# A hybrid decoder layer on eight cores: from the fourth block of queries on, two slots of three PSUM banks for scores and two banks for sums

## The chip, the cores and the metric

One Trainium2 chip, all 8 cores; each core computes one element of the batch, with no exchange between cores. The metric is the time of the slowest core in microseconds (us), median over runs of the whole program. ScalarE is ACT in the profile, VectorE DVE, GpSimd POOL, TensorE PE (its weight loads PEld) and SyncE SP.

## The reference, cut to what matters

The layer has an attention with three branches beside a gated convolution, an output projection, and a SwiGLU feed-forward part with a causal width-3 convolution. S = 4096 positions, D = 1024, 8 query heads of 64 columns in 2 groups with a shared key and value. What the change touches is the attention and the output projection:

```
s = einsum(q, k) * 0.125 - slope * dist          # three branches, each with its own keys, values, mask
o_c = softmax(s_c) @ vc      # C: compressed keys, 255 of them; its probabilities summed over a group
imp = p_c.sum(heads) @ overlap                   # give each block of 64 keys an importance
idx = top_k(where(forced, 1e4, where(valid, imp, -1)), 16)
o_s = softmax(s_s over the 16 chosen blocks) @ v_s        # S: selected keys
o_w = softmax(s_w over the last 512 keys) @ v_w           # W: window
attn = g0 * o_c + g1 * o_s + g2 * o_w
x = x + gate1 * (concat(norm(attn), norm(conv)) @ w_out)
```

## The kernel before, in words

The program has three parts: projections (to about 510 us), attention with the output projection woven in (to 1422 us), and the feed-forward part. The attention runs over 8 blocks of 512 queries (`tb` 0 to 7; "the fourth block" is block 3). A unit is one head of one branch in one block: W, S or C. `units` gives their order: the eight W of a block, then its S, and after each S the C of the same head of the next block (none in block 7).

Scores lie transposed, keys on partitions, 512 queries wide: one tile of 128 keys fills one PSUM bank of 2 KB. A W unit has 5 banks (from block 1 on), an S unit of block tb 4 tb full banks for the keys before the block and three for those on the diagonal, the last only 256 columns wide, a C unit 1 or 2. Masks on the diagonal are added by matmuls with a unit matrix. `plan` (L102) puts consecutive banks into packs of two (`SLOTB`); a bank narrower than 512 ends its pack. Each pack p uses one of two slots in turn:

- `scores(p)` on TensorE (L859) waits until the exponentials of pack p - 2 are done (L861), and fills the slot;
- ScalarE takes the exponential of the whole pack in one instruction into `PT` in SBUF (L991), three buffers in turn;
- `weighted(p)` on TensorE (L897) multiplies the probabilities with the values, and a column of ones gives the softmax sum; the results of a unit collect in one of 4 sum banks (`NSUM`, 128 queries x 65 or 128 columns four times, L913, L916).

TensorE's order is written out at L968 to L978: wait for the exponentials of p, `scores(p + 2)`, the fills due at p, `weighted(p)`. Fills are pieces of other work that use a sum bank too: B (a group's selection mask, 4 transposes), M (the normalized attention output of a group, transposed by 8 transposes; M0 and M1), X (a 128 x 512 piece of the output projection of the block before, 8 matmuls, cut into parts over the packs of a unit, L954) and T (transposes for the feed-forward part).

Sum banks are taken in rotation; who takes one waits on `s_rel` until VectorE has read its last user (L905, L924). VectorE works through the list `ten`, the order in which units and fills end. For a W or S unit: reciprocal of the sum (L1032), times gate (L1034), times the 256 results into `m_tmp` (L1038), which frees the bank; GpSimd adds `m_tmp` to `acc` (L1097). For a C unit: maximum, reciprocal, times gate (L1019 to L1023), the importances (L1027) and the result (L1029), which frees the bank. For X: times gate row into `mf_tmpo` (L1061), which GpSimd adds to the rows of x (L1115). For B: 2048 mask columns into `qS` (L1044). M: a copy (L1056). Besides, at fixed places of `ten` after the fourth and the eighth head: the squares' reduction (L1066), the selection of 16 blocks (`select`, 4 x max, replace, max, compare, L1000 to L1006), and the multiply that normalizes a group (L1069), which waits for GpSimd's power (L1122).

## Time and profile before

| | us |
|---|---|
| median of 3 runs | 2467.4 (2467.3 to 2469.6) |
| the profiled execution | 2473.7 |
| its slowest core (5), first to last instruction | 2472.1 |
| the other cores | 2439.0 to 2471.7 |
| TensorE, ScalarE, VectorE, GpSimd busy | 2192.4, 1256.1, 1184.8, 716.8 |
| attention of blocks 3 to 7, first exponential to last | 665.8 |

The profile is of the slowest core. The first five stretches of rows 1 are blocks 3 to 7, each with its W phase, the sixth is the W phase of block 7. A busy time counts the instructions of an engine, not its waits; a share over the whole span mixes three parts with different limits, so the rows that matter are those of the attention alone. TensorE's records overlap, as its matmuls are pipelined: the time from one start to the next is the price of one in a row, and the "mean ns" of a record is longer. In the timeline, "0.59 ... x2" are two matmuls from the first's start to the second's end, and the bracket behind a row is the idle time ahead of it with what ended it.

### The profile page before, as it was taken

To read this page: it belongs to the slowest core of one execution; us is meant where nothing else is said; L and a number is where in the kernel's file an instruction comes from. 1 tells how busy PE (TensorE), PEld (TensorE's weight loads), DVE (VectorE), ACT (ScalarE), POOL (GpSimd) and SP (SyncE) were. 2 spreads that over 40 slices of the span, in tenths; PEclk is the share of its full clock that TensorE was granted. 3 is DMA by queue.
4 is the path that set the end of the run, shared out by engine and by line. 5 is a ranking of instruction groups with operands and counts; after the bars stand their busy time and mean duration, and the time that the engine had idled before them with its cause. 6 is when DMAs were issued, how large, how long until landed. Compare 5 with 4: busy or idle time off the path is not lost. (4 is left out here: it accounts for less than half of the span.)

```text
span 2472.1 us, 55093 instructions; the slowest of 8 cores (2439.0 to 2472.1 us)
## 1 busy us (share of the span) xinstructions
PE 2192.4 (89%) x18771; PEld 1445.8 (58%) x18771; DVE 1184.8 (48%) x2733; ACT 1256.1 (51%) x1942; POOL 716.8 (29%) x642
## 2 busy tenths in 40 slices
PE   7899988977858888888888888999999999999998
PEld 7444444545535555555555556666666666666665
DVE  0376656445735444334331144555555555555554
ACT  1355544446648888888898922233323233333222
POOL 0543883034534323222221232111111111111111
PEclk9999999969979999999999999999999999999999
DMA  7941434338757212102040143000000000000000
GB/s 227 201 141 61 174 133 94 87 79 129 127 107 164 60 61 56 44 27 70 22 154 19 61 166 142 35 35 35 31 29 29 35 29 26 34 35 35 35 18 35
DMA packets 62779, 190.68 MB, mean 77 GB/s; under 512 B 10384, under 2 KB 34328, under 8 KB 59352
## 3 DMA queue, kind: packets, MB, share of 16 engines
q1 hardware_dynamic: 53168, 138.40, 16.6%
q0 software_dynamic: 9344, 48.77, 10.6%
q8 instruction: 162, 2.65, 0.4%
q14 instruction: 105, 0.86, 0.1%
HBM read 172.99 MB, written 61.60 MB: 95 GB/s over the span
## 5 line engine op out<-in xcount | busy, mean ns | idle before, releaser
L991 ACT ACTIVATE m_PT<-m_slot 128x1024 bf16<-128x1024 f32 (+2 forms) x768 | 723.4, 977 | 186.7 <-PE m_slot L890 63.7
L1326 ACT ACTIVATE f_A<-f_ring,pv 128x256 f32<-128x256 f32 x352 | 167.4, 475 | 723.5 <-PE f_ring L1291 723.5
L1370 DVE SCALAR_TENSOR_TENSOR f_t<-f_ring,pv,f_A 128x256 f32<-128x256 f32 x352 | 170.1, 483 | 453.5 <-ACT f_A L1326 453.5
L884 PE MATMUL m_slot<-m_qS,arena_k 128*128 128x512 bf16 (+3 forms) x1152 | 332.6, 363 | 61.3 <-ACT m_PT L991 47.0
L916 PEld LDWEIGHTS m_sum<-arena_w,m_PT 128*128 128x128 bf16 x5424 | 258.5, 99 | 137.7 <-issue 24.4
L916 PE MATMUL m_sum<-arena_w,m_PT 128*128 128x65 bf16 x5424 | 290.5, 195 | 18.2 <-DVE m_tmp L1038 13.0
L1097 POOL TENSOR_TENSOR mf_x1t<-mf_x1t,m_tmp 128x256 f32<-128x256 f32 x128 | 92.6, 724 | 346.5 <-DVE m_tmp L1038 346.4
L1372 DVE SCALAR_TENSOR_TENSOR f_t<-f_ring,pv,f_t 128x256 f32<-128x256 f32 x352 | 170.3, 484 | 38.9 <-DVE f_t L1370 2.8
L1413 POOL TENSOR_TENSOR mf_x1t<-mf_x1t,mf_tmpo 128x512 f32<-128x512 f32 x22 | 27.6, 1274 | 546.6 <-DVE mf_tmpo L1351 546.6
L423 PE MATMUL p_big<-p_hT,arena_q 128*128 128x512 bf16 x768 | 175.5, 379 | 0.0
L954 PE MATMUL m_sum<-mf_arena_t 128*128 128x512 bf16 x448 | 154.9, 387 | 23.1 <-DMA mf_arena_t<-mixc_scratch 21.5
L1379 DVE TENSOR_TENSOR f_act<-f_ring,f_t 128x256 bf16<-128x256 f32 x352 | 146.1, 415 | 1.4 <-ACT f_t L1329 0.4
L1329 ACT ACTIVATE f_t<-f_t 128x256 f32<-128x256 f32 x352 | 143.6, 408 | 1.0 <-DVE f_t L1372 1.0
L884 PEld LDWEIGHTS m_slot<-m_qS,arena_k 128*128 128x128 bf16 x1152 | 83.7, 97 | 96.3 <-issue 79.3
L1032 DVE RECIPROCAL m_rw<-m_sum 128x4 f32<-128x4 f32 x128 | 22.9, 179 | 229.1 <-PE m_sum L916 228.6
L1255 PE MATMUL f_down<-mf_arena_t,f_act 128*128 128x512 bf16 x512 | 130.7, 379 | 0.0
L1115 POOL TENSOR_TENSOR mf_arena_t<-mf_arena_t,mf_tmpo 128x512 f32<-128x512 f32 x56 | 71.0, 1268 | 205.7 <-DVE mf_tmpo L1061 205.3
L423 PE MATMUL p_big<-p_hT,arena_k 128*128 128x512 bf16 x512 | 123.2, 388 | 3.3 <-DVE p_nst L613 1.7
L1061 DVE TENSOR_TENSOR mf_tmpo<-m_sum,g1row 128x512 f32<-128x512 f32 x56 | 38.6, 690 | 180.7 <-PE m_sum L954 180.3
L423 PEld LDWEIGHTS p_big<-p_hT,arena_q 128*128 128x128 bf16 x768 | 74.5, 98 | 84.9 <-issue 1.1
L890 PE MATMUL m_slot<-arena_x,ident_bf 128*128 128x128 bf16 x512 | 102.9, 229 | 0.0
L716 POOL TENSOR_SCALAR p_adt<-p_wr,p_siluc 128x512 f32<-128x512 f32 x56 | 93.4, 1668 | 9.5 <-POOL p_ada L718 8.2
(266 smaller groups left out, 3982.4 us busy)
## 6 DMA issues: line engine op xcount, KB each, us to landing
p_wr<-w_ada POOLq DMA_DIRECT2D x8, 2304.0 KB, 12.4
w_ffn_scratch<-w_ffn POOLq DMA_DIRECT2D x22, 768.0 KB, 11.4
arena_x<-x SPq DMA_DIRECT2D x32, 512.0 KB, 7.7
mf_arena_t<-x SPq DMA_DIRECT2D x32, 512.0 KB, 10.6
out<-mf_arena_t SPq DMA_DIRECT2D x32, 512.0 KB, 2.7
mf_x1t<-out SPq DMA_DIRECT2D x11, 1024.0 KB, 4.9
out<-mf_x1t SPq DMA_DIRECT2D x11, 1024.0 KB, 4.0
p_wr<-w_ada SPq DMA_DIRECT2D x4, 2048.0 KB, 12.6
```

The costliest lines, as they stand in the source:

```text
L423: m = E.matmul(out=out, lhsT=w[:, kc, c0:c0 + 128], rhs=h[:, kc, :], start=(kc == 0), stop=(kc == 7))
L884: m = E.matmul(out=o, lhsT=ksT[:, g, kt * 128:(kt + 1) * 128], rhs=qS[:, h, c0:c1], start=(i == 0), stop=not dg, skip_group_check=True)
L890: m = E.matmul(out=o[:, 0:128], lhsT=ident_bf[:], rhs=Ldiag[:], start=False, stop=True, skip_group_check=True)
L916: m = E.matmul(out=sm[:, s * 128:s * 128 + 65], lhsT=lt, rhs=V[:, kt, 0 if kind == "S" else 1, g, :], start=st_, stop=sp, skip_group_check ...
L954: m = E.matmul(out=o[:], lhsT=lt, rhs=wout[:, kc, hf * 512:(hf + 1) * 512], start=(kc == 0), stop=(kc == 7), skip_group_check=True)
L991: E.activation(out=PT[p % 3][:, 0:n], in_=slot[p % len(SLOTB)][:, 0:n], func=AF.Exp).then_inc(s_exp, 1)
L1255: m = E.matmul(out=down[i][:], lhsT=act[k % NA][:, (i // 2) * 128:(i // 2 + 1) * 128], rhs=wd(c, i % 2), start=(c == 0), stop=(c == NFF - 1))
L1326: E.activation(out=A0[k % 3][:], in_=ring[place["G", fb, c] % 4][:, 0:TBF], func=AF.Identity, scale=fw(0, c)).then_inc(s_A, 1)
L1329: E.activation(out=tt[(k - 1) % 3][:], in_=tt[(k - 1) % 3][:], func=AF.Silu).then_inc(s_silu, 1)
L1370: E.scalar_tensor_tensor(out=tt[k % 3][:], in0=G[:, 1:TBF + 1], scalar=fw(1, c), in1=A0[k % 3][:], op0=ALU.mult, op1=ALU.add).then_inc(s_t ...
L1372: E.scalar_tensor_tensor(out=tt[k % 3][:], in0=G[:, 2:TBF + 2], scalar=fw(2, c), in1=tt[k % 3][:], op0=ALU.mult, op1=ALU.add).then_inc(s_t ...
L1379: E.tensor_tensor(out=act[(k - 1) % NA][:], in0=ring[place["U", fp, cp] % 4][:, 0:TBF], in1=tt[(k - 1) % 3][:], op=ALU.mult).then_inc(s_ac ...
```

## The change

From block 3 on (`TB_LATE`) packs have three banks, and the two slots take banks 0 to 5; two banks (6 and 7) are left for sums and fills. Before that all is as it was. The first two packs of the new layout (`late`) wait until both old slots are through and the old sum banks are read. A sum bank is no longer taken in rotation but as the one that has been free longest. The list of places for X is new: in blocks 3 to 6 one X a head (before, two in some heads and none in the first), its parts from the third pack of the unit on; in block 7 none in the last two heads, where T and M come one head later.

For W and S units of the new layout VectorE first copies the bank (`so`, 4 x 65 columns), which frees it, and works on from the copy; for B it copies 64 x 512 (`bm`), which frees the bank, and adds from the copy. GpSimd waits for these on a semaphore of their own (`s_tmp`), and the scores of S wait for the mask rows on `s_qm`. C, X, M and T are handled as before. Buffers move into space that is free at the time.

```diff
-SLOTB = [2, 2]
-NSUM = 4
+SLOTB = [2, 3]
+TB_LATE = 3
...
     for u, (kind, tb, h) in enumerate(us):
+        if u == at["W", TB_LATE, 0]:
+            if cur:
+                packs.append(cur)
+                cur = []
+            late = len(packs)
...
-            if len(cur) == SLOTB[len(packs) % len(SLOTB)] or sum(p[2] - p[1] for p in pieces) < TB:
+            if len(cur) == SLOTB[late is not None] or sum(p[2] - p[1] for p in pieces) < TB:
...
-            fills += [("X", tb - 1, i, at["S", tb, 1 + 6 * i // 8]) for i in range(8)]
-    fills += [("T", 0, 0, at["S", NTB - 1, 5]), ("T", 0, 1, at["S", NTB - 1, 5]), ("M", NTB - 1, 0, at["S", NTB - 1, 6])]
+            for i in range(8):
+                h = 1 + 6 * i // 8 if tb < TB_LATE else i if tb + 1 < NTB else min(i, 2 + i // 2)
+                fills.append(("X", tb - 1, i, at["S", tb, h]))
+    fills += [("T", 0, 0, at["S", NTB - 1, 6]), ("T", 0, 1, at["S", NTB - 1, 6]), ("M", NTB - 1, 0, at["S", NTB - 1, 7])]
...
+        if first[u] >= late and us[u][0] == "S":
+            points = points[:1] + list(range(first[u] + 2, last[u] + 1))
+            if any(fills[g][0] == "M" and fills[g][1] + 1 == us[u][1] for g in mine):
+                points = points[:1] if kind == "M" else points[1:]
+                mine = [f]
+            elif len(mine) == 1:
+                points = points[1:]
...
+    free = [(-1, b, None) for b in range(2 * SLOTB[0], 8)]
+    for n, (p, begins, k) in enumerate(events):
+        if begins:
+            usable = [x for x in free if x[1] >= 2 * SLOTB[1] or ends[k] < late - 3]
+            _, place[k], prev[k] = got = min(usable)
+            free.remove(got)
+        else:
+            ten.append(k)
+            free.append((n, place[k], k))
...
+                def slot(p):
+                    n = SLOTB[p >= late]
+                    return banks[:, (p % 2) * n * 512:((p % 2) * n + n) * 512]
...
-                            if p >= len(SLOTB):
-                                E.wait_ge(s_exp, p - len(SLOTB) + 1)
-                            sl = slot[p % len(SLOTB)]
+                            if p >= 2:
+                                E.wait_ge(s_exp, p if p == late else p - 1)
+                            if p in (late, late + 1):
+                                E.wait_ge(s_rel, old + 1)
+                            sl = slot(p)
...
+                                    early_out = first[i] >= late
+                                    if early_out:
+                                        E.tensor_copy(out=so[k % 2], in_=ov[:, :, 0:65]).then_inc(s_rel, 1)
+                                        E.wait_ge(s_rel, t + 1)
+                                        ov = so[k % 2]
                                     E.reciprocal(out=rw[:, i % 2, 4:8], in_=ov[:, :, 64]).then_inc(*kd.up())
...
-                                    E.tensor_tensor(out=tmp[k % 2][:], in0=ov[:, :, 0:64], in1=bc(rw[:, i % 2, 8:12], 64), op=ALU.mult).then_inc(s_rel, 1)
+                                    E.tensor_tensor(out=tmp[k % 2][:], in0=ov[:, :, 0:64], in1=bc(rw[:, i % 2, 8:12], 64),
+                                                    op=ALU.mult).then_inc(s_tmp if early_out else s_rel, 1)
...
                                 if kind == "B":
+                                    rows = src[64:128, 0:256].bitcast(BF16)
+                                    early_out = un >= at["W", TB_LATE, 0]
+                                    if early_out:
+                                        E.tensor_copy(out=bm[64:128, :], in_=rows).then_inc(s_rel, 1)
+                                        E.wait_ge(s_rel, t + 1)
+                                        rows = bm[64:128, :]
```

How the order of instructions moves, at the two places that matter most. TensorE before, in block 5, from the scores behind the short pack of head 2 to the first X matmul woven into head 3 (L884 is a score matmul of S, L913 a sum of C, L916 a sum of S, L954 a matmul of X; "m_sum_read" is `s_rel`):

```order
L884 MATMUL m_slot<-m_qS,arena_k 128x512 [waits m_exp]
L884 MATMUL m_slot<-m_qS,arena_k 128x512
L913 MATMUL m_sum<-arena_w,m_PT 128x128 [waits m_sum_read]
L913 MATMUL m_sum<-arena_w,m_PT 128x128 x7
L884 MATMUL m_slot<-m_qS,arena_k 128x512 [waits m_exp]
L884 MATMUL m_slot<-m_qS,arena_k 128x512
L916 MATMUL m_sum<-arena_w,m_PT 128x65 [waits m_sum_read]
L916 MATMUL m_sum<-arena_w,m_PT 128x65 x7
L884 MATMUL m_slot<-m_qS,arena_k 128x512 [waits m_exp]
L884 MATMUL m_slot<-m_qS,arena_k 128x512
L954 MATMUL m_sum<-mf_arena_t 128x512 [waits m_sum_read,m_mixc0_in,m_wout,m_woutc_in]
```

There the X takes the bank of S of head 2, which ended before the C shown. The same place in the changed kernel (its L923 is a score matmul, L952 a sum of C, L955 a sum of S, L993 a matmul of X):

```order
L923 MATMUL m_banks<-m_qS,arena_k 128x512 [waits m_exp]
L923 MATMUL m_banks<-m_qS,arena_k 128x512 x2
L952 MATMUL m_banks<-arena_w,m_PT 128x128 [waits m_sum_read]
L952 MATMUL m_banks<-arena_w,m_PT 128x128 x7
L955 MATMUL m_banks<-arena_w,m_PT 128x65 [waits m_sum_read]
L955 MATMUL m_banks<-arena_w,m_PT 128x65 x3
L923 MATMUL m_banks<-m_qS,arena_k 128x512 [waits m_exp]
L923 MATMUL m_banks<-m_qS,arena_k 128x512 x2
L955 MATMUL m_banks<-arena_w,m_PT 128x65 x12
L923 MATMUL m_banks<-m_qS,arena_k 128x512 [waits m_exp]
L923 MATMUL m_banks<-m_qS,arena_k 128x512 x2
L993 MATMUL m_banks<-mf_arena_t 128x512 [waits m_sum_read,m_mixc0_in,m_wout,m_woutc_in]
```

C and S now share a pack, the C takes the bank that the X of head 2 has just left, S the other one, and the X of head 3 comes two packs later into the bank of that C.

VectorE in the changed kernel, in block 4, at the end of head 4 (L1112 is the X multiply, L1117 the reduction, L1073 the new copy, L1082 the multiply into `m_tmp`, L1039 the first instruction of the selection):

```order
L1112 TENSOR_TENSOR mf_tmpo<-m_banks,g1row 128x512 [waits m_fill,m_x_add]
L1117 TENSOR_REDUCE mf_ssq<-mf_sqo 128x16 [waits m_square]
L1073 COPY arena_x<-m_banks 128x260 [waits m_pv]
L1076 RECIPROCAL m_rw<-arena_x 128x4 [waits m_sum_read]
L1078 TENSOR_TENSOR m_rw<-m_rw,arena_w 128x4 [waits m_dve_step]
L1082 TENSOR_TENSOR m_tmp<-arena_x,m_rw 128x256 [waits m_dve_step,m_acc_add]
L1039 MAX m_m<-arena_x 128x8 [waits m_imp_add]
```

and, after the rest of the selection, on to the C whose bank the next X takes:

```order
L1045 TENSOR_SCALAR arena_x<-arena_x,m_m 128x63 [waits m_dve_step]
L1120 TENSOR_TENSOR mf_arena_t<-mf_x1t,mf_rso 128x4x256 [waits m_rstd]
L1058 TENSOR_SCALAR m_rw<-m_banks 128x4 [waits m_pv]
L1060 RECIPROCAL m_rw<-m_rw 128x4 [waits m_dve_step]
L1062 TENSOR_TENSOR m_rw<-m_rw,arena_w 128x4 [waits m_dve_step]
L1066 TENSOR_TENSOR mf_xn<-m_banks,m_rw 128x252 [waits m_imp_add]
L1068 TENSOR_TENSOR mf_x1t<-m_banks,m_rw 128x4x64 [waits m_dve_step]
```

Before, the same instructions stood here without the copy, and another X multiply came between the selection and C.

## Rows read from the trace of the kernel before

**Rows 1.** Stretch, its length, PE, PEld, DVE, ACT, POOL busy (x), PEclk, DMA share, GB/s
```profile
756.56:860.60 104.04, 91.55 (x1096) 58.71 (x1092) 53.38 (x145) 86.05 (x93) 39.82 (x44) 1.00 0.47 113
860.60:979.60 119.00, 105.87 (x1248) 68.08 (x1248) 53.07 (x145) 101.53 (x110) 37.06 (x38) 0.99 0.17 52
979.60:1114.40 134.80, 117.05 (x1408) 74.86 (x1408) 50.42 (x145) 117.01 (x125) 37.12 (x38) 1.00 0.15 46
1114.40:1264.50 150.10, 130.84 (x1568) 83.16 (x1568) 50.22 (x145) 133.06 (x141) 37.12 (x38) 1.00 0.14 41
1264.50:1422.40 157.90, 135.46 (x1664) 86.07 (x1665) 39.73 (x98) 142.54 (x153) 39.02 (x36) 1.00 0.24 88
1264.50:1287.30 22.80, 20.85 (x298) 16.16 (x298) 18.10 (x53) 20.54 (x22) 10.74 (x11) 1.00 0.62 212
```

**Rows 2.** Who waited for whom, TensorE, 756 to 1423 us: total, times, longest
```profile
PE m_slot L884 <- ACT m_PT L991: 43.5, 105, 1.4
...
PE m_slot L884 <- DVE m_tmp L1038: 0.9, 2, 0.5
```

**Rows 3.** Timeline of ScalarE at the end of a head in block 5
```profile
1027.63 1.30 ACT L991 ACTIVATE m_PT<-m_slot 128x1024 bf16<-128x1024 f32 x2
1029.98 1.94 ACT L991 ACTIVATE m_PT<-m_slot 128x1024 bf16<-128x1024 f32 x2 [1.05 <-PE m_slot L880]
```

**Rows 4.** Timeline of TensorE inside a head of block 7
```profile
1412.05 0.59 PE L884 MATMUL m_slot<-m_qS,arena_k 128*128 128x512 bf16 x2
1412.47 0.41 PE L916 MATMUL m_sum<-arena_w,m_PT 128*128 128x65 bf16 x8
1413.16 0.59 PE L884 MATMUL m_slot<-m_qS,arena_k 128*128 128x512 bf16 x2 [0.27 <-ACT m_PT L991]
...
1414.07 0.59 PE L884 MATMUL m_slot<-m_qS,arena_k 128*128 128x512 bf16 x2
```

**Rows 5.** Groups by line and shape, 756 to 1423 us
```profile
L991 ACT ACTIVATE m_PT<-m_slot 128x1024 bf16<-128x1024 f32 x572 | 566.8, 1024 | 86.3 <-PE m_sum L916 37.9 <-PE m_slot L880 16.8 <-PE m_slot L890 6.2
L991 ACT ACTIVATE m_PT<-m_slot 128x256 bf16<-128x256 f32 x39 | 14.8, 379 | 0.0
...
L1044 DVE TENSOR_TENSOR m_qS<-m_sum,arena_x 64x2048 bf16<-64x2048 bf16 x10 | 22.9, 2294 | 2.2 <-PE m_sum L931 2.0
```

**Rows 6.** Timeline of TensorE, VectorE and GpSimd at a head boundary of block 4
```profile
919.40 0.38 PE L954 MATMUL m_sum<-mf_arena_t 128*128 128x512 bf16 x1
920.99 0.59 PE L884 MATMUL m_slot<-m_qS,arena_k 128*128 128x512 bf16 x2 [0.48 <-ACT m_PT L991]
...
919.96 0.69 DVE L1061 TENSOR_TENSOR mf_tmpo<-m_sum,g1row 128x512 f32<-128x512 f32 x1 [6.83 <-PE m_sum L954]
920.91 1.24 DVE L1034 TENSOR_TENSOR m_rw<-m_rw,arena_w 128x4 f32<-128x4 f32 x1
922.32 0.42 DVE L1038 TENSOR_TENSOR m_tmp<-m_sum,m_rw 128x256 f32<-128x256 f32 x1 [0.17 <-DVE m_rw L1034]
...
923.88 0.41 DVE L1029 TENSOR_TENSOR mf_x1t<-m_sum,m_rw 128x256 f32<-128x256 f32 x1
...
920.85 1.27 POOL L1115 TENSOR_TENSOR mf_arena_t<-mf_arena_t,mf_tmpo 128x512 f32<-128x512 f32 x1 [6.85 <-DVE mf_tmpo L1061]
```

**Rows 7.** Timeline of VectorE in the W phase of block 5
```profile
985.59 1.21 DVE L1066 TENSOR_REDUCE mf_ssq<-mf_sqo 128x16 f32<-128x1024 f32 x1
...
987.02 0.17 DVE L1034 TENSOR_TENSOR m_rw<-m_rw,arena_w 128x4 f32<-128x4 f32 x1
...
987.70 0.22 DVE L1000 MAX8 m_m<-arena_x 128x8 f32<-128x64 f32 x1
...
992.57 1.22 DVE L1069 TENSOR_TENSOR mf_arena_t<-mf_x1t,mf_rso 128x1024 bf16<-128x1024 f32 x1
```

**Rows 8.** Block 2: timeline of TensorE, then a stretch as in rows 1
```profile
737.14 0.28 PE L916 MATMUL m_sum<-arena_w,m_PT 128*128 128x65 bf16 x4 [3.56 <-DVE m_tmp L1038]
...
738.40:741.60 3.20, 3.20 (x24) 1.92 (x22) 2.32 (x13) 1.79 (x3) 0.03 (x1) 0.50 1.03 123
```

More of the change, by code:

```diff
@@ L104, in plan @@
     us = units()
-    packs, cur, first, last = [], [], {}, {}
+    at = {k: u for u, k in enumerate(us)}
+    packs, cur, first, last, late = [], [], {}, {}, None
     for u, (kind, tb, h) in enumerate(us):
+        if u == at["W", TB_LATE, 0]:
[3 more added lines that the diff above has]
+            late = len(packs)
         for pieces in unit_banks(kind, tb, h):
@@ L115, in plan @@
         packs.append(cur)
-    at = {k: u for u, k in enumerate(us)}
     fills = []
@@ L145, in plan @@
             if lo == 0:
-                begin(("f", f))
+                events.append((p, True, ("f", f)))
             if hi == 8:
-                ten.append(("f", f))
-        for u in sorted({u for u, _ in packs[p]}):
-            if first[u] == p:
-                begin(("u", u))
-            if last[u] == p:
-                ten.append(("u", u))
+                events.append((p, False, ("f", f)))
+        for b, (u, pieces) in enumerate(packs[p]):
+            if first[u] == p and all(v != u for v, _ in packs[p][:b]):
+                events.append((p, True, ("u", u)))
+            if last[u] == p and all(v != u for v, _ in packs[p][b + 1:]):
+                events.append((p, False, ("u", u)))
+    ends = {k: p for p, begins, k in events if not begins}
+    ten, place, prev = [], {}, {}
+    free = [(-1, b, None) for b in range(2 * SLOTB[0], 8)]
[7 more added lines that the diff above has]
+            free.append((n, place[k], k))
+    old = max(ten.index(k) for k in ten if place[k] < 2 * SLOTB[1])
     prev = {k: -1 if v is None else ten.index(v) for k, v in prev.items()}
-    return us, packs, first, last, fills, before, ten, prev, place
+    return us, packs, first, last, fills, before, ten, prev, place, late, old
 def build_program():
@@ L771, in _ @@
                         E.wait_ge(s_gates, 8)
-            us, packs, first, last, fills, before, ten, prev, place = plan()
+            us, packs, first, last, fills, before, ten, prev, place, late, old = plan()
             at = {k: i for i, k in enumerate(us)}
@@ L785, in build_program @@
             n_add = {}
+            n_late = {}
             n_imp = {}
@@ L790, in build_program @@
                     n_add[t] = len(n_add)
+                    if first[i] >= late:
+                        n_late[t] = len(n_late)
                 if w == "u" and us[i][0] == "C" and us[i][1] >= TB_SEL:
@@ L845, in build_program @@
                 wk = sb("wk", [128, 64]); m8 = sb("m8", [128, 16])
-                slot = [st.enter_context(nc.psum_tensor(f"m_slot{i}", [128, 512 * n], F32)) for i, n in enumerate(SLOTB)]
-                sums = [st.enter_context(nc.psum_tensor(f"m_sum{i}", [128, 512], F32)) for i in range(NSUM)]
+                banks = st.enter_context(nc.psum_tensor("m_banks", [128, 4096], F32))
+                sums = [banks[:, i * 512:(i + 1) * 512] for i in range(8)]
+                def slot(p):
+                    n = SLOTB[p >= late]
+                    return banks[:, (p % 2) * n * 512:((p % 2) * n + n) * 512]
                 s_qs = sem("m_qS_in")
```

34 lines of the change are left out of this document (19 added, 15 removed).

## The prediction

> **What bounds the kernel now.** The busy shares by stretch come first [rows 1]: the five blocks that the change touches fill 665.8 us (104.0, 119.0, 134.8, 150.1 and 157.9). ScalarE and TensorE are both busy for most of it, neither all the time. The waits of TensorE in that stretch say why [rows 2]: the largest is on ScalarE's exponentials, 43.5 us in 105 pieces, and on a sum that VectorE has not yet read there is next to nothing (0.9). The timeline shows the loop. ScalarE can start a 1024-wide exponential .92 us after the one before (two in 1.30 us, of which the second, 256 wide, takes .38) [rows 3]. But the score pairs of one slot start 2.02 us apart (1412.05 and 1414.07) [rows 4], 1.01 a pack: the exponential 1.02, then about .25 to the first score matmul (TensorE idles .27), .22 to the second (two in .59), and the rest of 2.02, .53, until ScalarE starts. With two slots ScalarE has nothing else to do in that time. After a short pack it is worse: the pack after a 256-wide one starts 1.43 us after it [rows 3], since its scores had to wait for the exponential before.
>
> **What wider slots give if nothing else waits.** Two widths [rows 5] put a column at .84 ns, so 512 more make an exponential 1.45 us long and its start-to-start time 1.35. The loop of a slot becomes 2.02 + .43 + .22 = 2.67, 1.33 a pack, so ScalarE's 1.35 decides. TensorE needs, for a pack with one X matmul, 4 x .215 + 12 x .03 [rows 4] and .12 for two semaphore waits, 1.34: all three limits meet, and none can catch up a delay. The pack after a short one starts 1.64 after it (one matmul more than in rows 3), in block 7, which has no C, 1.53.
> One head of S with what is woven in is then, in block 7, 10 x 1.35 + 1.53 = 15.0 us, in block 6 9 x 1.35 + 1.64 = 13.8, in block 5 8 x 1.35 + 1.64 = 12.4. In blocks 4 and 3 TensorE's own sum is longer: 22.5 and 18.5 bank passes at .215, 74 and 58 sums at .03, C .44 (eight of 128 columns at a quarter of .215), X 8 x .215, waits 1.2, together 10.4 and 9.0. Eight heads: 120.2, 110.2, 99.2, 83.2 and 72.0. A W phase has 40 banks, 13.3 packs; five mask matmuls (.27) and a wait (.11) lengthen each loop, so (2.67 + .38) / 2 = 1.52 a pack, 20.3 us against 22.8 in the last row of rows 1. The blocks would take 92.3, 103.5, 119.5, 130.5 and 140.5, together 586.3. **Gain without bank waits: 79.5 us.**
>
> **What two sum banks cost.** The order shows what moves: the first X matmul of a head now wants the bank of C, which VectorE frees after X, S and C in turn; before, X took a bank given back before C was summed.
> The price of VectorE's chain, from a boundary of block 4 [rows 6]: last X matmul at 919.40, X multiply from 919.96, S's reciprocal, L1034 for 1.24 us, m_tmp, C's five steps, the last over at 924.29. That is 4.89 us. The change puts a copy of 260 columns and a wait ahead of the reciprocal: .43 (L1038 reads 256 columns of PSUM in .42) and .11. I charge nothing for them: L1034 takes .17 alone (987.02 [rows 7]) and here ends as GpSimd's 1.27 us add does, at 922.12, so up to 1 us more ahead of it vanishes in that hold. Upper end: .54 x 28 = 15 us.
> The Trainium skill, "SBUF — State Buffer", section "Who interferes with whom", has a rule that speaks against this change: a VectorE instruction with two SBUF inputs is fully blocked by a GpSimd instruction that reads SBUF and came first. m_tmp now reads the copy, so it joins the instructions that can be held. In rows 6 m_tmp starts .2 us after the add is over, so by the rows the sum stays. Were m_tmp held as long as L1034 is there, 1.24 - .17, at each of the 28 boundaries below, it would be 30 us more by the rule. I take the rows.
> To wake TensorE takes .15, and four more semaphore waits ahead of a first X matmul .42 (a score group with two such waits idles .48 [rows 6], without them .27 [rows 4]). So the next X starts 4.89 + .57 = 5.46 us after the last one. How long it would take unhindered, counted from the start of the short exponential: scores of the next pack until 1.33, one X and 12 sums until 1.90, scores until 2.54, last X at 2.75; the next exponentials start at 1.64, 2.99 and 4.34, the last is over at 5.79, + .25 + 3 x .215 = 6.69. That is 3.94 us. TensorE stands 1.5 us, and since all three limits are equal, ScalarE loses the same. There are 28 such boundaries, 7 in each of blocks 3 to 6: **+41 us** (four are a little less). At the four from C to W it is .8: **+3**. Ends: 0, as in rows 2, and 56, with the copy.
> At one boundary of each of these blocks VectorE has, ahead of C, the reduce 1.21, the selection 4.87 and the normalizing multiply 1.22 too [rows 7]; .7 of it falls into the hold: 6.6 more, four times, **+26**.
> In W phases selection and multiply come ahead of W2's release, and the B transposes want that bank. VectorE, counted from W1's last sum: .3, copy and m_tmp 1.5, 4.9, 1.2, copy .4, wake .2, that is 8.5; TensorE is there after three packs and a score group, 5.6. Lost 2.9. W4 wants B's bank within the same pack, .8; W6 wants M's, 1.0 (M's copy taken like X's multiply, .69 [rows 6]). Five phases of 4.7: **+23**.
> B's add of 2.29 us [rows 5] now comes after the bank is free, but M1's copy stands in VectorE's queue behind it, and X wants M1's: 1.5 x 5, **+8**.
> That VectorE can hold TensorE so is seen in block 2, even with four banks: TensorE stood 3.56 us on m_tmp [rows 8]. The granted clock after it was .50, the 1.2 GHz level, for 3.2 us. I take it that the four stops of 8 us each bring 4 to 5 us at that level, 2.5 us lost each, **+10**, and that shorter stops bring nothing; upper end for those 15.
> Entering the new layout (both slots and all old banks drained) and M0 in the last pack instead of 15 packs earlier: **+3**.
> Sum of the waits: 41 + 3 + 26 + 23 + 8 + 10 + 3 = 114, less 79.5, is **+34 us**. The feed-forward part starts some 5 us after the last exponential and fetches its weights from then on, so it moves along whole. The profiled execution took 2473.7 us (span 2472.1), 6.3 above the median of the runs shown, 2467.4: 2507.7 on the first, **2501** on the second.
>
> **Rivals.**
> 1. *The banks come in time* (faster). TensorE may be late at X anyway, or the chain through C start sooner. For it: rows 2 have hardly such a wait in 666 us; against it: X took an earlier bank there. Place: last X of a head to first X of the next. Price: 28 times what that takes over 3.94 us. Point of decision: 4.3 us, since the other waits leave 79.5 - 70 = 9.5 us to lose. With 3.94, and half of the W and B waits (15.5): 79.5 - 26 - 10 - 3 - 15.5 = 25 gained, 2442.
> 2. *Only the long stops count* (no change). The 28 boundaries cost .3 each, all else as above: 79.5 - 70 - 8 = 1.5 gained, 2466.
> 3. *The short stops drop the clock too, and the copy is not hidden* (slower still). Rows 8 have the drop after 3.56 us; for the copy speaks that GpSimd's add may have begun earlier. 15 + 15 more: 2531.
> 4. *1536 columns cost more than the slope says.* Each .1 us is 37 us over 371 such packs. Rows 5 leave no room for it within two banks; across three no row here shows it. Inside the upper tail.
>
> **How the numbers follow.** Forecast 53%, rivals 3 and 4 together 15, rival 2 5, rival 1 27: slower 68%, no change 5, faster 27. No change is within .2%, 5 us, which is what a measurement of this kernel can tell. The range goes down past rival 1's point to 2432, and up past rival 3's to 2538, with 2 in 10 left out; the slower cases' own range is 2478 to 2538.
>
> **What would show it.** Right: 1536-wide exponentials of 1.45 us, 1.35 apart inside a head; TensorE's waits on VectorE near 100 us where hardly any stood, about 28 of 1.5 and four of 8; the low clock after those four; the blocks at about 121, 130, 146, 157 and 147 us, only the last shorter than before. Wrong: 4 us from a head's last X to the next head's first, or block 5 below 130 us. Then the chain through C is not what TensorE meets, and rival 1 holds.

## The result, and the profile after

The changed kernel takes 2529.8 us (median of 4 runs, 2526.4 to 2536.9), the kernel before on the same chip 2468.5 (2467.3 to 2470.5): a ratio of 1.0247, 95% interval 1.0231 to 1.0263. **It is 61 us slower**; 34 had been forecast. The profiled execution took 2528.5 us, its slowest core is core 2 with a span of 2527.0. All numbers of the changed kernel below are from that core, unless another is named. In some executions the cores of one die run at a lower granted clock and take longer; the ratios below leave such executions out, and where the profiled one was such, its trace is read on a core of the other die.

The stretches of blocks 3 to 7 come first, as in [rows 1], and under them the W phase of block 5 and 4.7 us within it:

```profile
754.60:874.20 119.60, 90.40 (x1047) 58.83 (x1058) 56.40 (x160) 80.51 (x62) 38.69 (x43) 0.93 0.41 91
874.20:1008.10 133.90, 105.26 (x1228) 67.76 (x1244) 58.77 (x162) 96.83 (x70) 37.04 (x38) 0.91 0.16 46
1008.10:1161.50 153.40, 118.73 (x1401) 75.72 (x1421) 58.62 (x162) 110.40 (x86) 37.06 (x38) 0.93 0.13 40
1161.50:1322.80 161.30, 129.15 (x1545) 83.70 (x1569) 58.49 (x162) 124.10 (x94) 37.06 (x38) 0.94 0.13 38
1322.80:1480.10 157.30, 130.81 (x1650) 85.87 (x1672) 47.92 (x116) 134.46 (x106) 40.27 (x37) 0.97 0.26 92
1008.10:1039.10 31.00, 23.98 (x322) 18.45 (x321) 21.39 (x60) 20.02 (x15) 11.96 (x12) 0.89 0.51 142
...
1028.80:1033.50 4.70, 4.70 (x44) 3.49 (x42) 3.91 (x9) 1.52 (x2) 0.73 (x1) 0.50 0.03 10
```

The five blocks take 725.5 us instead of 665.8: 59.7 more, so all of the loss is here. ScalarE's busy time is smaller in each (80.5 for 86.1, 134.5 for 142.5): its wider operations save what they should. The seventh column is the granted clock: 0.99 to 1.00 before, 0.91 to 0.97 now. Twice what is missing to 1 times the length is the time at the lower level, 1.2 GHz: 16.7 + 24.1 + 21.5 + 19.4 + 9.4 = 91 us, against some 3 before.

TensorE's waits from 754 to 1480 us, as in [rows 2] (total, times, longest):

```profile
PE m_banks L993 <- DVE mf_x1t L1068: 62.9, 28, 7.7
PE m_banks L970 <- DVE arena_x L1073: 21.9, 5, 4.4
PE m_banks L923 <- ACT m_PT L1030: 12.8, 25, 1.4
...
PE m_banks L993 <- DVE mf_arena_t L1107: 7.9, 4, 2.0
...
PE m_banks L955 <- DVE mf_xn L1092: 4.1, 6, 0.8
PE m_banks L955 <- DVE arena_x L1073: 3.4, 4, 0.9
PE m_banks L955 <- DVE mf_arena_t L1107: 2.6, 4, 0.7
PE m_banks L982 <- DVE arena_x L1073: 2.1, 1, 2.1
```

The wait on exponentials (third line) went from 43.5 us to 12.8. In its place stand waits on sums that VectorE has not read: X (L993) behind C's last product 28 times, 24 of 1.2 to 1.6 us and four of 7.3 to 7.7; the mask rows' transposes (L970) five times; the first X of a block behind M's copy four times, and once, in block 3, M's transposes (L982).

ScalarE's groups by shape, which answer to [rows 5], show what the wider operation costs:

```profile
L1030 ACT ACTIVATE m_PT<-m_banks 128x1536 bf16<-128x1536 f32 x371 | 518.6, 1452 | 162.8 <-PE m_banks L923 88.9 <-PE m_banks L932 31.8 <-PE m_banks L929 23.4
...
L1030 ACT ACTIVATE m_PT<-m_banks 128x256 bf16<-128x256 f32 x17 | 6.4, 378 | 0.0
```

A head boundary of block 4, which answers to [rows 6] (start, length, engine, line; in brackets the idle time before):

```profile
932.23 0.59 PE L993 MATMUL m_banks<-mf_arena_t 128*128 128x512 bf16 x2
...
933.00 0.69 DVE L1112 TENSOR_TENSOR mf_tmpo<-m_banks,g1row 128x512 f32<-128x512 f32 x1 [7.01 <-PE m_banks L993]
933.61 0.42 DVE L1073 COPY arena_x<-m_banks 128x260 f32<-128x260 f32 x1
933.90 1.27 POOL L1169 TENSOR_TENSOR mf_arena_t<-mf_arena_t,mf_tmpo 128x512 f32<-128x512 f32 x1 [7.02 <-DVE mf_tmpo L1112]
...
934.41 0.78 DVE L1078 TENSOR_TENSOR m_rw<-m_rw,arena_w 128x4 f32<-128x4 f32 x1
...
935.36 0.42 DVE L1082 TENSOR_TENSOR m_tmp<-arena_x,m_rw 128x256 f32<-128x256 f32 x1 [0.17 <-DVE m_rw L1078]
...
936.24 0.44 DVE L1062 TENSOR_TENSOR m_rw<-m_rw,arena_w 128x4 f32<-128x4 f32 x1
...
936.93 0.41 DVE L1068 TENSOR_TENSOR mf_x1t<-m_banks,m_rw 128x256 f32<-128x256 f32 x1
938.00 0.38 PE L993 MATMUL m_banks<-mf_arena_t 128*128 128x512 bf16 x1 [1.56 <-DVE mf_x1t L1068]
939.53 1.45 ACT L1030 ACTIVATE m_PT<-m_banks 128x1536 bf16<-128x1536 f32 x1 [1.38 <-PE m_banks L923]
```

The last X of a head starts at 932.45 (the second of the pair at 932.23), the first of the next at 938.00: 5.55 us, where 5.46 had been worked out. TensorE stands 1.56 us and ScalarE idles 1.38 right behind it. The product L1078 works on four columns and takes 0.78 us: it ends as GpSimd's addition does, at 935.2. C's own gate product L1062 is held too, by GpSimd's next addition, that of S's result to `acc`: 0.44 us for the 0.17 of such a product alone.

The W phase of block 5, which answers to [rows 7] and, for the clock, to [rows 8]:

```profile
1016.38 0.52 PE L955 MATMUL m_banks<-arena_w,m_PT 128*128 128x65 bf16 x12
...
1017.28 1.21 DVE L1117 TENSOR_REDUCE mf_ssq<-mf_sqo 128x16 f32<-128x1024 f32 x1
1018.41 0.41 DVE L1073 COPY arena_x<-m_banks 128x260 f32<-128x260 f32 x1
...
1019.88 0.22 DVE L1039 MAX8 m_m<-arena_x 128x8 f32<-128x64 f32 x1
...
1025.09 1.22 DVE L1120 TENSOR_TENSOR mf_arena_t<-mf_x1t,mf_rso 128x1024 bf16<-128x1024 f32 x1
1026.22 0.42 DVE L1073 COPY arena_x<-m_banks 128x260 f32<-128x260 f32 x1
...
1026.90 0.58 PE L970 MATMUL m_banks<-ident_bf,arena_x 128*128 128x128 bf16 x4 [4.43 <-DVE arena_x L1073]
1028.40 0.60 PE L955 MATMUL m_banks<-arena_w,m_PT 128*128 128x65 bf16 x8 [0.70 <-DVE mf_xn L1092]
...
1030.96 1.45 ACT L1030 ACTIVATE m_PT<-m_banks 128x1536 bf16<-128x1536 f32 x1 [6.89 <-PE m_banks L932]
```

The first row is W1's last sums, over at 1016.90. Its copy comes at 1018.41, since the head reduction of the block before stands ahead of it. Then selection and normalization stand ahead of the copy that frees W2's bank, as forecast, and TensorE stands 4.43 us. Behind that comes what the forecast did not have: from 1028.8 to 1033.5 TensorE is busy 4.70 of 4.70 us at half the clock, while ScalarE works 1.52 (last row of the first table). A stop of 4.4 us with 0.7 behind it makes ScalarE idle for 6.89.

Phase by phase: the S phases of blocks 3 to 7 take 92.5, 100.6, 122.4, 130.5 and 127.0, together 573.0 (before 548.5); the W phases 27.0, 33.4, 31.0, 30.7 and 30.2, together 152.3 (before 117.2). The forecast, with its waits put where they arise, makes about 576 and 125.

### The profile page after: what moved, and what is told of

The parts are those of the page before. It is cut to its first block and busy times, and to the rows that moved or that the text cites. A ratio compares the mean times of both kernels' runs of the same rounds, so it can differ in the third digit from the quotient of the medians.

```text
span 2527.0 us, 53982 instructions; the slowest of 8 cores (2503.7 to 2527.0 us)
## 1 busy us (share of the span) xinstructions
PE 2171.0 (86%) x18478; PEld 1446.0 (57%) x18771; DVE 1219.5 (48%) x2823; ACT 1221.9 (48%) x1742; POOL 720.8 (29%) x642
## 3 DMA queue, kind: packets, MB, share of 16 engines
q1 hardware_dynamic: 53168, 138.40, 16.7%
## 5 line engine op out<-in xcount | busy, mean ns | idle before, releaser
L1030 ACT ACTIVATE m_PT<-m_banks 128x1536 bf16<-128x1536 f32 (+4 forms) x568 | 689.9, 1262 | 277.8 <-PE m_banks L923 108.8
L923 PE MATMUL m_banks<-m_qS,arena_k 128*128 128x512 bf16 (+3 forms) x1078 | 302.0, 369 | 31.6 <-ACT m_PT L1030 15.5
L955 PEld LDWEIGHTS m_banks<-arena_w,m_PT 128*128 128x128 bf16 x5424 | 248.3, 101 | 112.5 <-issue 38.3
L955 PE MATMUL m_banks<-arena_w,m_PT 128*128 128x65 bf16 x5424 | 274.6, 199 | 23.5 <-DVE mf_xn L1092 4.1
L993 PE MATMUL m_banks<-mf_arena_t 128*128 128x512 bf16 x421 | 142.8, 394 | 105.9 <-DVE mf_x1t L1068 62.9
L1112 DVE TENSOR_TENSOR mf_tmpo<-m_banks,g1row 128x512 f32<-128x512 f32 x56 | 38.7, 690 | 379.5 <-PE m_banks L993 379.4
L923 PEld LDWEIGHTS m_banks<-m_qS,arena_k 128*128 128x128 bf16 x1152 | 92.8, 99 | 82.6 <-issue 35.3
L993 PEld LDWEIGHTS m_banks<-mf_arena_t 128*128 128x128 bf16 x448 | 42.4, 100 | 161.7 <-issue 129.0
L1309 PE MATMUL f_down<-mf_arena_t,f_act 128*128 128x512 bf16 x465 | 121.0, 379 | 2.5
L929 PE MATMUL m_banks<-arena_x,ident_bf 128*128 128x128 bf16 x512 | 104.5, 235 | 1.4 <-ACT m_PT L1030 1.4
```

Of the source, the lines that this page charges most:

```text
L923: m = E.matmul(out=o, lhsT=ksT[:, g, kt * 128:(kt + 1) * 128], rhs=qS[:, h, c0:c1], start=(i == 0), stop=not dg, skip_group_check=True)
L955: m = E.matmul(out=sm[:, s * 128:s * 128 + 65], lhsT=lt, rhs=V[:, kt, 0 if kind == "S" else 1, g, :], start=st_, stop=sp, skip_group_check ...
L993: m = E.matmul(out=o[:], lhsT=lt, rhs=wout[:, kc, hf * 512:(hf + 1) * 512], start=(kc == 0), stop=(kc == 7), skip_group_check=True)
L1030: E.activation(out=PT[p % 3][:, 0:n], in_=slot(p)[:, 0:n], func=AF.Exp).then_inc(s_exp, 1)
L1309: m = E.matmul(out=down[i][:], lhsT=act[k % NA][:, (i // 2) * 128:(i // 2 + 1) * 128], rhs=wd(c, i % 2), start=(c == 0), stop=(c == NFF - 1))
```

## The experiments

Each is the changed kernel with one edit, but for the combinations. The kernel before ran beside each, on several chips (medians of 2473.9 to 2481.9), so I compare **ratios to the kernel before**; the changed kernel stands at 1.0247. S and W are sums over blocks 3 to 7 of one core (573.0 and 152.3 in the changed kernel).

**Selection later.**
```diff
-later_sel.setdefault(t + 2, []).append((tb, g))
+later_sel.setdefault(t + (3 if tb > TB_LATE and g == 0 else 2), []).append((tb, g))
...
+moved = TB_LATE <= tb < NTB - 1 and g == 0
-later_red.setdefault(t + 2, ...);  later_out.setdefault(t + 3, ...)
+later_red.setdefault(t + (4 if moved else 2), ...);  later_out.setdefault(t + (5 if moved else 3), ...)
```


> The changed kernel, with VectorE's selection, head reduction and normalization of the first group of heads done one to two steps later in the S phases of blocks 3 to 6, behind C's bank instead of ahead of it. Theory (TensorE's four stops of 7.3 to 7.7 us come from this order alone, and each is followed by some 7 to 10 us at the low clock): the four stops shrink to the 1.2 to 1.6 us of the other heads, 24 us less, and the low clock behind them goes too, worth 2 to 4 us each: 2490 to 2503 us against 2529.8 of the changed kernel. Rival (VectorE's time is what is short at these heads, the stops only move to the next wait): S phases of blocks 3 to 6 keep their sum of 446 us within 6, 2524 to 2532 us.


Measured: 2505.8 us, ratio 1.0136 (1.0083 to 1.0189), 27 us less than the changed kernel by the ratios. S 546.7, the phases of blocks 3 to 6 together 419.8 for 446.0. The four long stops are gone in blocks 5 and 6 (1.3 to 1.4 us instead); in blocks 3 and 4 they moved in part to S's bank (5.0 and 3.8 us). The order made them: in blocks 5 and 6 nothing is left of them, and the phases' sum fell by 26 where the rival had 6 at most. In blocks 3 and 4 the rival has a part of the truth, since about half of the stop came back at the next wait.

**X one pack later.**
```diff
-points = points[1:]
+points = points[2 if us[u][1] < NTB - 1 and kind == "X" else 1:]
```


> The changed kernel, with the first matmuls of each head's projection (X) one pack later in the S phases of blocks 3 to 6, so that its eight pairs go to one pack fewer. Theory (24 stops of 1.2 to 1.6 us cost their full length): 34 us less at most, the four long stops 1.3 us shorter each: 2490 to 2505 us. Second theory (TensorE has no room in blocks 3 and 4, where its work per pack is as long as ScalarE's; the stops are worth their length in blocks 5 and 6 alone): 12 to 20 us less, 2510 to 2518. Rival (the stops are hidden in slack anyway): 2526 to 2532.


Measured: 2506.0 us, ratio 1.0124 (1.0080 to 1.0167), 30 us less. S 544.0. All 24 short stops are gone, the four long ones are 5.6 to 6.7 us. The second theory falls by its size, and blocks 3 and 4 gained too (86.4 and 95.0 us for 92.5 and 100.6). But the stops on C's bank, 62.9 us before, sum to 23.7 now: 39 us of them are gone for 29 us of time. Block 5 lost 9.9 us of stops and is 10.0 us shorter; blocks 3 and 4 lost 20 us of stops and are 12 us shorter. So there a microsecond of stop costs less than a microsecond.

**No copy of W's and S's sums.**
```diff
-early_out = first[i] >= late
+early_out = False
```


> The changed kernel without VectorE's copy of W's and S's sums: their bank is freed by the product behind the reciprocal, as before the change; the mask rows are still copied. Theory (in S phases the copy lies in time in which VectorE is held by GpSimd's addition anyway, and in W phases VectorE is the bound, so eight copies of 0.4 us and their waits come off its path): S phases of blocks 3 to 7 stay at their sum of 573 us within 8, W phases fall from 152 us by 2 to 4 each, to 132 to 142; 2510 to 2525 us. Rival (the copy is what frees the banks in time, as the change means it to): TensorE waits for W's and S's banks 1 to 1.5 us more at each of some 60 units where ScalarE has no work stored, W phases grow to over 155 us, the time to 2540 to 2570.


Measured: 2502.4 us, ratio 1.0114 (1.0071 to 1.0157), **33 us less**. Both sides missed: W fell by 4 us only (148.4), S by 27 (546.2). The boundary of block 4 again, in this kernel (core 5):

```profile
927.05 0.17 DVE L1076 TENSOR_TENSOR m_rw<-m_rw,arena_w 128x4 f32<-128x4 f32 x1
927.06 1.29 POOL L1167 TENSOR_TENSOR mf_arena_t<-mf_arena_t,mf_tmpo 128x512 f32<-128x512 f32 x1 [7.70 <-DVE mf_tmpo L1110]
927.39 0.42 DVE L1080 TENSOR_TENSOR m_tmp<-m_banks,m_rw 128x256 f32<-128x256 f32 x1 [0.17 <-DVE m_rw L1076]
...
927.96 0.28 PE L953 MATMUL m_banks<-arena_w,m_PT 128*128 128x65 bf16 x4 [0.35 <-DVE m_tmp L1080]
...
928.27 0.17 DVE L1060 TENSOR_TENSOR m_rw<-m_rw,arena_w 128x4 f32<-128x4 f32 x1
928.31 0.72 POOL L1149 TENSOR_TENSOR mf_x1t<-mf_x1t,m_tmp 128x256 f32<-128x256 f32 x1
...
928.71 0.41 DVE L1066 TENSOR_TENSOR mf_x1t<-m_banks,m_rw 128x256 f32<-128x256 f32 x1
```

Without the copy the gate product L1076 starts just ahead of GpSimd's addition, by 10 to 13 ns at 27 heads, and takes 0.17 us. With the copy (L1078 above) it starts 0.51 us behind the addition at all 28 boundaries and is held, 0.78 us each time. C's gate product (L1060 here, L1062 above) goes the same way: 0.17 us, 0.04 ahead of GpSimd's next addition, for 0.44, 0.31 behind it. C's last product ends 2.96 us after X's multiply began (926.16), with the copy 4.34 (933.00 to 937.34): of the 1.38 us between, about 0.52 is the copy with its wait, 0.61 the first hold and 0.27 the second. The copy isn't hidden in the hold: it brings both holds about. What TensorE pays without it is waiting on S's product, 0.3 us at 27 places and 1.5 at five; at these five the gate product starts 0.34 to 0.39 us behind the addition and is held 0.9.

This is a rule of the Trainium skill at work ("SBUF — State Buffer", "Who interferes with whom"): "Issue order, not op shape, decides who blocks." The trace agrees: 12 ns ahead the product takes 0.17 us, 0.51 us behind it takes 0.78.

**GpSimd's addition of the projection cut to 8 columns.**
```diff
+o = o[:, 0:8] if k >= 2 * 4 * (TB_LATE - 1) else o
-E.tensor_tensor(out=o, in0=o, in1=tmpo[k % 2][:], op=ALU.add)
+E.tensor_tensor(out=o, in0=o, in1=tmpo[k % 2][:, 0:o.shape[1]], op=ALU.add)
```


> The changed kernel with GpSimd's addition of the projection to the stream cut from 512 to 8 columns in blocks 2 to 7 (the rest of that addition is left out of the output). The gate product L1078 at a head boundary takes 0.78 us while this addition runs, and 0.17 us where it got in 12 ns ahead of it in the kernel without the unit's copy. Theory (the copy is not hidden under the hold: it pushes the gate product behind the start of GpSimd's addition, so hold and copy both lie on C's chain): 24 stops of 1.2 to 1.6 us shrink by 0.6 to 0.8, S phases of blocks 3 to 6 from 446 to 426 to 432, 2508 to 2516 us. Rival (the hold is of no weight, or comes from something else): the gate product stays at 0.7 us or more and the time within 5 us of 2530.


This kernel leaves most of the projection's addition out of the output. Measured: 2517.5 us, ratio 1.0160 (1.0132 to 1.0187), 21 us less. S of blocks 3 to 6 is 428.5. All instances of the product now take about 0.17 us, as this kernel's group for its line says (shortest, median, longest in ns):

```profile
L1078 DVE TENSOR_TENSOR m_rw<-m_rw,arena_w x80: 164/166/286, 759.7 to 1454.0; 128x4 f32<-128x4 f32 x80
```

The stops of 1.2 to 1.6 us shrink to 0.6 to 0.9: 0.6 of each was the first hold. Of the rest about 0.5 is the copy, and 0.27 the hold of C's gate product, which still takes 0.43 us here.

**C copied out too.** At each boundary S's bank is copied, then C's, and both are worked on from SBUF.
```diff
 E.tensor_copy(out=so[k % 2], in_=ov[:, :, 0:65]).then_inc(s_rel, 1)
+if t in pair:                       # S, followed by C
+    E.wait_ge(s_pv, unit_banks_end[pair[t]])
+    E.tensor_copy(out=cc, in_=sums[place["u", pair[t]]]...).then_inc(s_rel, 1)
...
-acc of C: .then_inc(s_rel, 1)
+acc of C: .then_inc(s_cacc, 1)
```


> The changed kernel, with C's sums copied out at once too: at each head boundary of the S phases VectorE copies S's bank, then C's (512 columns, an estimated 0.6 us by L1068's 0.41 us for 256), and only then works on both from SBUF; the selection, reduction and normalization no longer stand ahead of the release. Theory (all 28 head boundaries' stops and the clock drop behind the four long ones hang on C's bank alone): 24 x 1.4 + 4 x 7.4 = 63 us of stops go, with the clock 70 us: 2460 to 2475 us, the S phases' sum from 573 to 505 to 515. Rival (TensorE's own work or VectorE's, longer by 28 copies, takes over in blocks 3 and 4): 30 to 45 us less, 2485 to 2500, with blocks 3 and 4 nearly unchanged. W phases stay at 30 us each in both.


Measured: ratio 0.9999 (0.9970 to 1.0029), 61 us less than the changed kernel. S 502.4, with no stop on C's bank left; W 162.1. The four long stops and the 24 short ones were one thing, C's bank, and were worth 70 us with the clock behind them. The W phases missed: they did not stay, they took 10 us more. Their stop ahead of the mask rows' transposes is 5.2 to 5.6 us in blocks 4 to 7, for 4.4, and TensorE waits for the copies of W's sums at eight more places, 5 us together.

**W phases in the old layout**, S phases in the new one; each change of layout waits for the exponentials and sums whose banks it takes over.
```diff
-if len(cur) == SLOTB[late is not None] or ...
+if len(cur) == SLOTB[now] or ...        # now: kind S and tb >= TB_LATE
-E.wait_ge(s_exp, p if p == late else p - 1)
+E.wait_ge(s_exp, p if set(slot_banks(p)) & set(slot_banks(p - 1)) else p - 1)
```


> The changed kernel, but with the layout per phase: W phases of blocks 3 to 7 on two slots of two banks and four sum banks as before the change, S phases on two slots of three and two sum banks. W's units are not copied out. Theory (in W phases the two sum banks, with the copies and the work of VectorE ahead of each release, cost more than the longer exponentials give): the five W phases go from 152 us back to the 117 to 119 of before plus up to 2 each for the two turns of layout, 120 to 130; S phases stay at 573; 2497 to 2508 us. Rival (the time of W phases comes from S phases' leftovers, a store of work that is not there at their start): W phases stay over 140, 2518 us or more.


Measured: 2531.0 us, ratio 1.0210 (1.0182 to 1.0238), 9 us less. W 144.9 (core 3). W and the time are in the rival's range, but its reason is not shown. Not a clean test: the stop of 4.4 us ahead of the transposes is gone, but near the end of a W phase only the two banks outside the coming slots may be used, and TensorE stands there and at the turn:

```profile
1037.63 0.41 PE L962 MATMUL m_banks<-arena_w,m_PT 128*128 128x65 bf16 x8 [2.46 <-DVE m_tmp L1089]
1041.28 0.81 PE L930 MATMUL m_banks<-m_qS,arena_k 128*128 128x512 bf16 x3 [1.39 <-DVE m_tmp L1089]
```

Besides, the slowest core meets a wait that the changed kernel has on no core: its first X of block 3 waits for the load of the convolution's part.

```profile
798.76 1.01 PE L1000 MATMUL m_banks<-mf_arena_t 128*128 128x512 bf16 x2 [8.84 <-DMA mf_arena_t<-mixc_scratch]
```

On core 6 it is 10.3 us, on the six others nothing. The five blocks take 723 us on these two cores and 709 to 712 on the others, against 725 in the changed kernel. So the 9 us understate what the edit gave the attention; what made the load late was not tried.

**The same with C copied out.**


> The layout by phase as in the other kernel of this call, and C's sums copied out at once as in the kernel measured before at 2462 to 2484 us with S phases of 502 us and W phases of 162. Theory (the two causes are apart and add): W phases 120 to 130, S phases 500 to 506, together 40 less than 665.8 of the kernel before the change: 2425 to 2440 us, 1.2 to 1.7% under before. Rival (with the stops gone something of the memories' or the clock's takes over): 2450 us or more.


Measured: 2465.7 us, ratio 0.9948 (0.9930 to 0.9966). The two edits add (their two gains together make 0.9962), but W stays at 150.4, and the waits on the last banks above are here too (3.3 to 3.4 us in blocks 4, 5 and 7). The theory missed in size; the time is in the rival's range. The slowest core again waits for the load, 12.5 us once: S is 514.7 there and 501 to 508 on the others.

**No selection of the second group in W phases 3 to 7.**
```diff
-for s in range(4):
+for s in range(4 if g == 0 or tb < TB_LATE else 0):
...
+if g == 1 and tb >= TB_LATE:
+    d = E.tensor_scalar(out=selb[g][:, 3, 64:127], in0=imp[g][:, 3, 0:63], ...)
```


> The changed kernel without the selection of the second group of heads in the W phases of blocks 3 to 7 (twelve of VectorE's operations on 63 values, 4.5 us together, are left out; the mask rows then come from old thresholds). Theory (VectorE's row of work is what W phases wait for: eight units of 1.5, reduction, selection, normalization, mask rows and transposes are 22.9 us for a pace of 20.3, and the 4.3 to 4.4 us stop ahead of the mask rows' transposes and the low clock behind it are its tail): the stop falls under 1 us, W phases go from 30.5 to 24.5 to 26 each, 2500 to 2508 us. Rival (the stop is replaced by waits on the single banks): W phases fall by under 2 each, 2520 us or more.


This kernel leaves out the thresholds of these groups, so its output is not the layer's. Measured: 2519.3 us, ratio 1.0180 (1.0156 to 1.0205), 17 us less, W 139.5. Both sides missed. The stop ahead of the transposes fell from 4.4 to 1.9 us, since reduction and normalization still stand there, and the clock fell behind it all the same (0.50 from 1022 to 1025 us). So VectorE's sum is not the bound: by the expectation's own count it is 18.4 us without the selection, and the phases still take 27.9 on average. And a shorter stop is not enough.

**VectorE's work in W phases spread**, nothing taken out: the selection in four pieces behind W1 to W4, the normalization behind W5, the mask rows' addition behind M's copy.
```diff
-later_sel.setdefault(t + 2, []).append((tb, g))
+for q in range(4): later_sel.setdefault(t_unit("W", tb, 1 + q), []).append((tb, g, q, q + 1))
...
-later_out.setdefault(t + 3, []).append((tb, g))
+later_out.setdefault(t_unit("W", tb + 1, 5), []).append((tb, g))
...
-E.tensor_tensor(out=qS[...], in0=rows, ...)            # behind B's copy
+mask_adds.setdefault(t_fill("M", tb - 1, j), (tb, j))  # done behind M's copy
```


> The changed kernel, with VectorE's extra work of W phases 3 to 7 spread: the selection of the second group in four pieces, one behind each of W's heads 1 to 4, the normalization behind head 5, and each addition of mask rows behind the copy of the following transposes (M) instead of ahead of it. Nothing is taken out. Rows now: stop of 4.4 us ahead of the mask rows' transposes and of 2.0 us ahead of the first projection in each W phase, and 10 to 13 us at the low clock behind them, in which TensorE is busy throughout (3.00 of 3.00 us) and ScalarE a third to two thirds. Theory (stops of 2 to 4 us drop the clock too, and this costs as much as the stops): W phases go from 30.5 to 22 to 24.5 each, the low clock goes, 2495 to 2505 us. Rival (VectorE's sum of 22.9 us in a phase that has 20.3 bounds it, and the clock is of no weight): 26.5 to 28 each, 2512 to 2520 us.


Measured: 2509.2 us, ratio 1.0133 (1.0114 to 1.0153), 28 us less. W 135.8 on core 6, 143.6 on core 0: some 26 us a phase where the clock held and 28 to 30 where it fell, both above the theory's 22 to 24.5, and it fell less often, not never. The time lies between theory and rival, and the average of the phases is in the rival's range or above it. This kernel gives **a price of the clock**, because the same phase of the same program ran with and without the fall. First core 1, then core 3; in each the W phase of block 4, then that of block 7:

```profile
853.90:880.00 26.10, 21.08 (x315) 16.41 (x314) 19.34 (x57) 19.98 (x14) 11.23 (x11) 1.00 0.60 169
1284.30:1313.60 29.30, 26.14 (x316) 20.05 (x315) 20.46 (x59) 20.02 (x15) 11.58 (x12) 0.77 0.54 186
```
```profile
863.00:892.80 29.80, 26.57 (x314) 20.18 (x313) 20.51 (x59) 20.10 (x15) 11.64 (x12) 0.77 0.53 148
1297.90:1323.60 25.70, 20.80 (x318) 16.42 (x316) 19.44 (x57) 19.95 (x15) 11.24 (x11) 1.00 0.66 211
```

At 1.00 the phases take 26.1 and 25.7 us, at 0.77 they take 29.8 and 29.3: 3.65 more for 13.6 us at the lower level, or **0.27 us for each**. The longest wait of TensorE on VectorE in block 4's phase is 2.0 us in both cores; in one the clock fell, in the other not. Where it held, TensorE waited 4.5 us on VectorE in the phase, where it fell 3.0: part of the slower matmuls lay in time that TensorE would have waited.

The changed kernel has such a pair with the same waits on both cores (4.4, 0.7, 0.5 to 0.7 and 0.4 to 0.5 us): its W phase of block 4, first on core 2, then on core 4.

```profile
874.20:907.60 33.40, 26.75 (x316) 20.45 (x316) 21.09 (x59) 20.14 (x15) 11.96 (x12) 0.74 0.48 132
858.90:888.60 29.70, 22.98 (x317) 17.77 (x317) 21.26 (x60) 19.82 (x14) 11.95 (x12) 0.89 0.53 148
```

By the seventh column 17.4 and 6.5 us are at the lower level, for 3.7 us of time: **0.34 us for each**.

**The edits together**: C copied out behind S's product, no copy of units, VectorE's work spread.


> Three edits together on the changed kernel: C's sums copied out at once at the head boundaries of S phases (behind S's product, whose own copy is gone), no copy of W's and S's sums, and VectorE's work in W phases spread as in the other kernel of this call; three banks and two sum banks stay from block 3 on. Theory (stops on the two sum banks and the clock behind them are all that the wider exponentials lost, and VectorE has the time once it is in another order): S phases 495 to 505 and W phases 110 to 125, together 40 to 60 less than the 665.8 of the kernel before the change: 2410 to 2428 us, 1.7 to 2.4% under before. Rival (without the copies W's banks come late again, as its TensorE waits of 0.5 us for S's product show): W phases over 135, 2440 us or more.


Measured: 2450.3 us, ratio 0.9879 (0.9854 to 0.9904). S 512.7, W 123.8, 636.6 in all, some 14 us at the lower clock. W phases are as the theory had them; S phases are 8 us above it, the five blocks 29 us under the 665.8 of before where 40 to 60 were expected, and the time is the rival's, though not for its reason (W phases over 135).

**The same with S's sums copied out again, W's not.**


> The best kernel so far (2450 us, 0.9879 of before; C's sums copied out at once, VectorE's work in W phases spread, no copy of units), but with S's sums copied out ahead of C's again, W's not. In that kernel S phases are 513 us, with 16 stops of 0.8 to 1.5 us of TensorE for S's product; in the one with both copies and unspread W phases they are 502. Theory (the gains of the two add): S phases 500 to 504, W phases stay at 124, 2438 to 2445 us, 1.2 to 1.6% under before. Rival (the copy pushes S's gate product behind the start of GpSimd's addition and delays C's product and the mask of work behind it): no gain, 2448 us or more.


Measured: **2440.8 us, ratio 0.9854 (0.9827 to 0.9880)**, the best: 36 us below the kernel before and, by the ratios, 97 below the changed one. S 499.2, W 127.2. Its five blocks on core 6, and what TensorE still waits for there:

```profile
766.80:1393.20 626.40, 557.95 (x6956) 358.85 (x6953) 278.32 (x754) 543.07 (x415) 194.45 (x194) 0.99 0.25 70
```
```profile
PE m_banks L932 <- ACT m_PT L1039: 11.4, 24, 1.4
PE m_banks L964 <- DVE m_tmp L1108: 9.3, 14, 1.0
PE m_banks L932 <- DVE m_qS L1061: 5.7, 5, 3.3
```

The clock is back at 0.99. The forecast's 586 without any wait plus 28 us of TensorE's stops of 0.8 us and more make 615; the trace has 626, and the 12 between are open.

## Why the prediction came out as it did

Sign and main mechanism held; two steps failed, on the copy and on the clock, and the loss was 26 us larger in the five blocks than forecast.

- **Exponentials, as forecast.** 1.452 us for 1.45, and inside a head 1.35 apart. The gain of 79.5 us itself was seen in no kernel: the nearest, with 626.4 us and 28 us of stops, leaves 12 us of it open.
- **28 boundaries, the four long ones among them, as forecast.** 5.55 us from X to X for 5.46; 62.9 us of stops for 41 + 26 = 67, and 1.9 for 3 at the four from C to W. The experiments on the order and on C's copy show the cause.
- **"I charge nothing for the copy": wrong reasoning, right chain.** The chain with the hold in it is what the trace has. But I took the hold from a boundary where the product started 0.06 us behind GpSimd's addition, and did not ask what 0.06 us less would do. Only four gate products in the five blocks of the kernel before take 1.2 us so, all in block 4 (five more take 0.9); that the new layout holds it at all 28 boundaries, and so the sum came out, was luck. In it the product starts 0.01 us ahead unless the copy is there. So the copy costs copy and holds, 33 us, more than twice the upper end of 15. The rule on two SBUF inputs did not touch m_tmp at the boundaries, as the sum had it; it did once in each W phase of blocks 4 to 7 (0.72 us, at 1016.64 in block 5).
- **W phases, mis-sized.** TensorE reaches the transposes 5.6 us after W1's last sum (1016.90 to 1022.47), as worked out, but VectorE's chain takes 10.0 (to 1026.90) and not 8.5: it began 1.5 us after that sum and not 0.3, with the reduction of 1.21 us ahead of W1's copy, which the sum had only at the boundaries of S. So the stop is 4.4 and not 2.9. With the waits behind it (4.1 and 2.6) that is 28.6 us for 23. The first X of a block stood 2.0 us and not 1.5, and in block 3 M's transposes 2.1: 10.0 for 8.
- **"Shorter stops bring nothing" of the clock: wrong, the step that failed.** 91 us at the lower level, behind stops of 2.0 and 4.4 us as well as the long ones. At 0.27 to 0.34 us each that is 25 to 31 us for 10. The price itself was too high too, 0.5 and more (2.5 for 4 to 5); what was off is how much time falls under it. The half of rival 3 on the clock happened. That its time of 2531 is next to the measured one is luck: its half on the copy would have made 6.0 us from X to X, and 5.55 came.
- **What is left.** 62.9 + 1.9 + 28.6 + 10.0, 3 for the entry as forecast (no row measures it) and 25 to 31 for the clock are 131 to 137; less 79.5, that is 52 to 58 of 59.7. Some 5 more are short waits that had no term (3.4 behind S's copy in the waits of L955, 1.7 in those of L952 behind X's multiply). So nothing large is missing. But the sum takes each stop at its full length, which the run with X later bears out in block 5 and not in 3 and 4, and the 79.5 was not seen: how the loss divides between stops and clock is open by some 10 us.
- **Rivals.** 1 and 2 fall at their own point of decision: 5.55 us from X to X, not 4.3. (Their sums leave out the 3 us from C to W; with it the point is 4.2, and nothing changes.) Rival 4 falls by the 1.452 us. Blocks of 121, 130, 146, 157 and 147 us were forecast and 120, 134, 153, 161 and 157 came. Block 7 was to be ten us shorter than before and is as long (157.3 for 157.9), since its W phase lost what its S phase gained (30.2 for 22.8, 127.0 for 135.1).

The price of the clock was read from cores of one execution that run the same program, not set by an experiment. Why it falls on one core and not on another behind the same stop was not tried.

## What to carry to other kernels

When banks are moved from sums to scores, list for each remaining bank what VectorE does between the last matmul into it and its release, and copy out first the one that TensorE wants next; here that was C's, which the change left out, and with it and a better order of VectorE's work the wide layout won 1.5% instead of losing 2.5%. A copy put ahead of a chain moves everything in it: look what starts on the other engine within some tenths of a microsecond. And a price for stops must include the slower matmuls behind them, for short stops too.
